# Pooling means moved from VectorE to GpSimd, and the bias tables' loads placed before the second attention's projections

### What is the reference?

```python
# first layer: z = h @ w_in gives q, k, v, f_logit, u
attn = _fox_attention(q, k, v, log_sigmoid(f_logit + b_f))   # causal, 8 heads of 64
# _multiscale_pool: group g of 128 channels, windows 2, 4, 8, 16
mean = (csp[:, 1:] - lo) / jnp.minimum(count, w)[None, :, None]
outs.append(jnp.einsum('bsc,cd->bsd', mean - ug, pool_w[g]))
pool = jnp.concatenate(outs, axis=-1) * pool_scale
x = x + g1 * (jnp.concatenate([attn, pool], axis=-1) @ w_out)
...
# second layer: neighbourhood attention on a 64-wide grid, relative bias
bias = rpb[:, row_off[None, :, None], col_off[:, None, :]]
logits = logits + bias
```

### What was edited?

Mixer: ScalarE copies each group's u into a buffer of its own and the new gpsimd function forms the means there; the products and their splitting move into FirstAttention (pool_tensor, pool_high, pool_low), behind the last scores, into banks 0 to 3. The load of pool_w is issued at the start of ScalarE's program. SecondAttention: the loads of the tables wait for the end of the normalisation (h_lo) in place of the end of the projections; the buffers that lay where the tables go (weight rooms w2, ln1_tmp, head_norm) are placed elsewhere.

```diff
-MISC = ("rms0", "mod0", "mod1", "f_turn", "F", "F_row", "pool0", "pool1", "pool2", "pool3", "mod2",
+MISC = ("rms0", "mod0", "mod1", "f_turn", "F", "F_row", "mod2",
...
-        def rooms(name, at, n):
-            return [(self.place(f"{name}{r}_hi", at + 2 * r * n, n, F32R),
-                     self.place(f"{name}{r}_lo", at + (2 * r + 1) * n, n, F32R)) for r in range(3)]
-        first, mlp = rooms("w1", 0, DC * P), rooms("w_mlp", 0, HC * P)
-        second, third = rooms("w2", 19456, DC * P), rooms("w3", 20480, DC * P)
+        def rooms(name, places, n):
+            return [(self.place(f"{name}{r}_hi", at, n, F32R), self.place(f"{name}{r}_lo", at + n, n, F32R))
+                    for r, at in enumerate(places)]
+        in_row = lambda at, n: [at + 2 * r * n for r in range(3)]
+        first, mlp = rooms("w1", in_row(0, DC * P), DC * P), rooms("w_mlp", in_row(0, HC * P), HC * P)
+        second, third = rooms("w2", (8192, 10240, 26624), DC * P), rooms("w3", in_row(20480, DC * P), DC * P)
...
-        self.pool_w = shaped(m.place("pool_w", 14336, 4 * P), 4, P)
+        m.pool_w = shaped(m.place("pool_w", 25600, 4 * P), 4, P)
-        self.u = [m.place(f"pool_u{i}", 28672 + i * T, T) for i in range(3)]
+        m.u = [m.place(f"pool_u{g}", 26624 + g * T, T) for g in range(4)]
+        self.sums = [m.place(f"pool_sum{i}", 24576 + i * T, T) for i in range(2)]
...
-        t.wait_ge(S["pool_in"], 16)
-        for g in range(4):
-            bank = misc_begin(t, m, f"pool{g}")
-            t.wait_ge(S["pooled"], g + 1)
-            t.do.matmul(bank, self.pool_w[:, g, :], self.pool_steps(g)[2], start=True, stop=True).then_inc(S["misc_ready"], 1)
         self.sum_modulation(t, 2)
...
-        self.pool(v, 0)
...
-        for g in range(4):
-            bank = misc_wait(v, m, f"pool{g}")
-            v.wait_ge(S["pooled_hi"], g + 1)
-            v.do.scalar_tensor_tensor(out=m.pooled[1][g], in0=bank, scalar=m.v("pool_scale", g),
-                                      in1=m.pooled[0][g].bitcast(F32), op0=ALU.mult, op1=ALU.subtract).then_inc(S["misc_free"], 1)
-            if g < 3:
-                self.pool(v, g + 1)
...
+    def gpsimd(self, g):
+
+        m, S = self.m, self.m.sem
         counts = shaped(m.c("pool_count"), 4, 16)
-        steps, src, other = self.pool_steps(g)
-        u = self.u[0]
-        v.wait_ge(m.column_free(n), COLUMN[n] // 3 + 1)
-        for dst, of, reach in steps:
-            v.step(v.do.tensor_tensor(dst[:, reach:], of[:, reach:], of[:, :T - reach], ALU.add))
-            v.step(v.do.tensor_copy(dst[:, 0:reach], of[:, 0:reach]))
-            v.settle()
-        v.step(v.do.scalar_tensor_tensor(out=other, in0=src, scalar=1.0 / POOL_WINDOWS[g], in1=u, op0=ALU.mult, op1=ALU.subtract))
-        v.settle()
-        v.step(v.do.tensor_tensor(other[:, 0:16], src[:, 0:16], counts[:, g, :], ALU.mult))
-        v.settle()
-        v.do.tensor_tensor(other[:, 0:16], other[:, 0:16], u[:, 0:16], ALU.subtract).then_inc(S["pooled"], 1)
+        for group in range(4):
+            n = PIECE_U + group
+            u, src, reach = m.u[group], m.u[group], 1
+            g.wait_ge(m.column_free(n), COLUMN[n] // 3 + 1)
+            g.wait_ge(S["pooled"], group)
+            while reach < POOL_WINDOWS[group]:
+                dst = self.sums[1 if src is self.sums[0] else 0]
+                g.step(g.do.tensor_tensor(dst[:, reach:], src[:, reach:], src[:, :T - reach], ALU.add))
+                g.step(g.do.tensor_copy(dst[:, 0:reach], src[:, 0:reach]))
+                g.settle()
+                src, reach = dst, 2 * reach
+            other = self.sums[1 if src is self.sums[0] else 0]
+            g.step(g.do.tensor_tensor(other[:, 0:16], src[:, 0:16], counts[:, group, :], ALU.mult))
+            g.step(g.do.tensor_scalar(other[:, 16:], src[:, 16:], 1.0 / POOL_WINDOWS[group], None, ALU.mult))
+            g.settle()
+            g.do.tensor_tensor(u, other, u, ALU.subtract).then_inc(S["pooled"], 1)
...
+        a.do.dma_start(m.pool_w, d["pool_w"].rearrange("g c d -> c g d")).then_inc(S["pool_in"], 16)
...
-        a.wait_ge(S["h_lo"], DC)
-        a.do.dma_start(self.pool_w, d["pool_w"].rearrange("g c d -> c g d")).then_inc(S["pool_in"], 16)
...
-            if done == PIECE_U:
-                self.copy_u(a, 0)
-        a.wait_ge(S["misc_free"], MISC.index("f_turn") + 1)
-        a.step(a.do.activation(self.a, self.y, ACT.Abs))
-        a.settle()
-        a.step(a.do.activation(self.a, self.a, ACT.Exp, scale=-1.0))
-        a.settle()
-        a.do.activation(self.a, self.a, ACT.Ln, bias=m.c("ones")[:, 0:1]).then_inc(S["f_exp"], 1)
+            if n == PIECE_OUT:
+                a.wait_ge(S["misc_free"], MISC.index("f_turn") + 1)
+                a.step(a.do.activation(self.a, self.y, ACT.Abs))
+                a.settle()
+                a.step(a.do.activation(self.a, self.a, ACT.Exp, scale=-1.0))
+                a.settle()
+                a.do.activation(self.a, self.a, ACT.Ln, bias=m.c("ones")[:, 0:1]).then_inc(S["f_exp"], 1)
+            if done >= PIECE_U:
+                a.wait_ge(S["piece"], done + 1)
+                a.do.activation(m.u[done - PIECE_U], m.column_bank(done), ACT.Copy).then_inc(m.column_free(done), 1)
...
+            if step == PAIRS + 1 and after_scores:
+                after_scores(t)
...
+            if n == len(UNITS) + 4 and after_scores:
+                after_scores(v)
...
-        self.core.tensor(t)
-        ready = lambda k: [(S["row_lo"], min(k + 1, TT)), (S["misc_free"], MISC.index("pool3") + 1)]
+        self.core.tensor(t, self.pool_tensor)
+        ready = lambda k: [(S["pooled_lo"], 4), (S["row_lo"], min(k + 1, TT))]
...
+    def pool_tensor(self, t):
+        m, S = self.m, self.m.sem
+        t.wait_ge(S["pool_in"], 16)
+        t.wait_ge(S["logits"], len(UNITS))
+        for g in range(4):
+            t.wait_ge(S["pooled"], g + 1)
+            t.do.matmul(m.bank[g], m.pool_w[:, g, :], m.u[g], start=True, stop=True).then_inc(S["pool_mm"], 1)
+
+    def pool_low(self, v):
+        m, S = self.m, self.m.sem
+        for g in range(4):
+            v.wait_ge(S["pooled_hi"], g + 1)
+            v.do.scalar_tensor_tensor(out=m.pooled[1][g], in0=m.bank[g], scalar=m.v("pool_scale", g), in1=m.pooled[0][g].bitcast(F32),
+                                      op0=ALU.mult, op1=ALU.subtract).then_inc(S["pooled_lo"], 1)
+
+    def pool_high(self, a):
+        m, S = self.m, self.m.sem
+        for g in range(4):
+            a.wait_ge(S["pool_mm"], 4)
+            a.do.activation(m.pooled[0][g], m.bank[g], ACT.Copy, scale=m.v("pool_scale", g)).then_inc(S["pooled_hi"], 1)
...
-        self.tmp = shaped(m.place("ln1_tmp", 25600, 4 * T), 4, T)
-        self.norm_tmp = [shaped(m.place(f"head_norm{i}", 27648 + i * 2 * T, 2 * T), 2, T) for i in range(2)]
+        self.tmp = shaped(m.place("ln1_tmp", 19456, 4 * T), 4, T)
+        self.norm_tmp = [shaped(m.place(f"head_norm{i}", 28672 + i * 2 * T, 2 * T), 2, T) for i in range(2)]
...
-        s.wait_ge(S["piece"], PIECE_V2 + 4)
-        s.wait_ge(S["normed"], 8)
+        s.wait_ge(S["h_lo"], 3 * DC)
```

More of the change, by code:

```diff
@@ L201 @@
     "slab0_in", "slab1_in", "slab2_in",
-    "pe_own", "dve_own", "act_own", "pool_own",
+    "dve_own", "act_own", "pool_own",
     "vec_turned", "vec", "x_turned", "x_even", "x_odd", "c_act", "mod_used",
@@ L207 @@
     "f_exp", "log_f",
-    "pooled", "pooled_hi", "x_final", "F_rows_mm", "F_rows_v", "F_rows_a",
+    "pooled", "pool_mm", "pooled_hi", "pooled_lo", "x_final", "F_rows_mm", "F_rows_v", "F_rows_a",
     "scores", "logits", "neg_max", "probs", "inverse", "scaled", "turned", "turned_v", "turned_a", "values",
@@ L505, in mod_slab @@
         return shaped(self.m.ring[SLAB_MOD[s] % SLABS], 2, MOD_W)
[L507 to L515, removed]
     def sync(self, s):
@@ L666, in vector @@
         self.keep_modulation(v, 2)
-    def pool(self, v, g):
+    def gpsimd(self, g):
         m, S = self.m, self.m.sem
-        n = PIECE_U + g
         counts = shaped(m.c("pool_count"), 4, 16)
-        steps, src, other = self.pool_steps(g)
-        u = self.u[0]
-        v.wait_ge(m.column_free(n), COLUMN[n] // 3 + 1)
-        for dst, of, reach in steps:
-            v.step(v.do.tensor_tensor(dst[:, reach:], of[:, reach:], of[:, :T - reach], ALU.add))
-            v.step(v.do.tensor_copy(dst[:, 0:reach], of[:, 0:reach]))
-            v.settle()
-        v.step(v.do.scalar_tensor_tensor(out=other, in0=src, scalar=1.0 / POOL_WINDOWS[g], in1=u, op0=ALU.mult, op1=ALU.subtract))
-        v.settle()
-        v.step(v.do.tensor_tensor(other[:, 0:16], src[:, 0:16], counts[:, g, :], ALU.mult))
-        v.settle()
-        v.do.tensor_tensor(other[:, 0:16], other[:, 0:16], u[:, 0:16], ALU.subtract).then_inc(S["pooled"], 1)
+        for group in range(4):
[14 more added lines that the diff above has]
+            g.do.tensor_tensor(u, other, u, ALU.subtract).then_inc(S["pooled"], 1)
@@ L772, in chunk, with tensor @@
```

(19 more changed lines are left out.)

### Where does the old version spend its time?

How to read it: one execution, slowest core, us unless ns; L and a number is a source line. 1 busy time by engine, 2 the same in 40 slices (tenths; PEclk the granted TensorE clock), 3 DMA queues, 4 the chain that set the end, 5 groups by cost and what they waited for, 6 DMA issues and landing times.

```text
span 2042.2 us, 20887 instructions
## 1 busy us (share of the span) xinstructions
PE 1713.0 (84%) x8697; PEld 1185.7 (58%) x8697; DVE 875.1 (43%) x1266; ACT 554.2 (27%) x923; POOL 140.9 (7%) x124
## 2 busy tenths in 40 slices
PE   4986888999999979478868889878688999999983
PEld 3764565788888836356648668756444444444440
DVE  5653544554355257286765545551621111111112
ACT  2222443443244143184543112221211111111110
POOL 0000000110011000210012121200000000000000
PEclk8987789999999989799988899879899999999996
DMA  9462001214422400801200000005069999999994
GB/s 369 177 241 83 0 28 55 83 49 122 128 63 75 162 0 0 172 25 43 83 0 1 1 1 1 1 1 229 24 255 386 397 390 392 387 384 391 396 367 167
DMA packets 120146, 312.87 MB, mean 153 GB/s; under 512 B 25713, under 2 KB 73841, under 8 KB 92273
## 3 DMA queue, kind: packets, MB, share of 16 engines
q1 hardware_dynamic: 101424, 235.33, 31.6%
q10 hardware_dynamic: 14016, 71.96, 8.7%
q0 software_dynamic: 4608, 4.21, 0.6%
HBM read 305.17 MB, written 18.87 MB: 159 GB/s over the span
## 4 chain that ended last, share of the span: by engine, by line
PE 70%; DVE 15%; ACT 7%; DMA 3%; issue 2%; SPq 1%; ACTq 1%; POOL 0%; DVEq 0%; POOLq 0%
PE bank L2170 11%; PE bank L146 9%; PE bank L147 9%; PE bank L148 9%; PE bank L2119 6%; PE bank L2188 5%; PE bank L1606 5%; DVE dn_conv L1465 2%; PE bank L424 1%; PE bank L823 1%; PE bank L1696 1%; PE bank L1695 1%; DVE w_lo L349 1%; DVE dn_c L1732 1%; PE bank L808 1%
## 5 line engine op out<-in xcount | busy, mean ns | idle before, releaser
L2170 PE MATMUL bank<-weight_ring,residual_T 128*64 128x512 f32 x768 | 230.4, 604 | 1.0 <-DVE indices L2366 1.0
L2415 DVE COPY y<-bank 128x512 f32<-128x512 f32 x32 | 22.1, 692 | 333.0 <-PE bank L2188 333.0
L2170 PEld LDWEIGHTS bank<-weight_ring,residual_T 128*64 128x64 f32 x768 | 69.9, 139 | 135.7 <-issue 130.8
L146 PE MATMUL bank<-mlp_hT_hi,w_mlp_hi 128*128 128x512 f32 x352 | 138.3, 393 | 9.9 <-DVE mlp_hT_lo L455 9.9
L147 PE MATMUL bank<-mlp_hT_lo,w_mlp_hi 128*128 128x512 f32 x352 | 137.6, 391 | 0.0
L148 PE MATMUL bank<-mlp_hT_hi,w_mlp_lo 128*128 128x512 f32 x352 | 137.6, 391 | 0.0
L349 DVE TENSOR_TENSOR w_mlp_lo<-weight_ring,w_mlp_hi 128x1024 fp32r<-128x1024 f32 (+1 forms) x60 | 79.8, 1332 | 134.0 <-ACT w_mlp_hi L342 134.0
L146 PE MATMUL bank<-hT_hi,w_hi 128*128 128x512 f32 (+2 forms) x272 | 115.4, 424 | 22.3 <-DVE w_lo L349 9.6
L349 DVE TENSOR_TENSOR w_lo<-weight_ring,w_hi 128x1024 fp32r<-128x1024 f32 x60 | 73.6, 1237 | 109.1 <-ACT w_hi L342 109.1
L2188 PE MATMUL bank<-expert_down,hidden 128*64 128x512 f32 x512 | 117.1, 600 | 0.5 <-ACT hidden L2474 0.5
L2170 PE MATMUL bank<-expert_up,residual_T 128*64 128x512 f32 x256 | 115.0, 603 | 0.0
(11 more groups left out here) (413 smaller groups left out, 3298.1 us busy)
## 6 DMA issues: line engine op xcount, KB each, us to landing
expert_down<-w_down_dram ACTq DMA_DIRECT2D x64, 1024.0 KB, 12.9
weight_ring<-w_gate_dram SPq DMA_DIRECT2D x48, 1024.0 KB, 6.8
weight_ring<-w_up_dram SPq DMA_DIRECT2D x48, 1024.0 KB, 11.1
weight_ring<-mod_w_dram SPq DMA_DIRECT2D x12, 2048.0 KB, 10.8
weight_ring<-w_in_dram SPq DMA_DIRECT2D x11, 2048.0 KB, 10.4
weight_ring<-ffn_up_dram SPq DMA_DIRECT2D x20, 1024.0 KB, 7.7
expert_up<-w_gate_dram SPq DMA_DIRECT2D x16, 1024.0 KB, 12.7
expert_up<-w_up_dram SPq DMA_DIRECT2D x16, 1024.0 KB, 17.0
```

The source lines that it names most:

```text
L146: t.do.matmul(out, lhs[0], rhs[0], start=first, stop=False)
L2170: last = t.do.matmul(bank[half * CAP:(half + 1) * CAP, :], src[:, k, at:at + CAP], sides[half][:, k], start=k == 0, stop=k == DC - 1)
L2415: v.do.tensor_copy(self.y[p % 2][:, 0:512], self.m.bank[3]).then_inc(sem["y_v"], 1)
```

### How fast was the old version?

| | |
|---|---|
| time, median of 3 (range) | 2048.37 us (2046.02 to 2049.4) |
| profiled execution: its own time / span | 2044.02 us / 2042.2 us |
| TensorE busy, mean granted clock | 1713.0 us (84%), 0.918 |
| VectorE / ScalarE / GpSimd busy | 875.1 / 554.2 / 140.9 us |
| chain that ended last, by engine | PE 70%, DVE 15%, ACT 7%, DMA 3%, issue 2%, SP queue 1% |

### What was predicted before the run?

One chain on one core, with TensorE waiting through pooling and table loading, was taken as the bound. 24.3 + 2 - 4 + 23.5 + 2 = 47.8 us off 2048.4 gave 2000.6; predicted 2000.5 us, between 1992 and 2009.

### What happened to the run time?

Faster: a run takes 2.3% less time than it did.

| | before | after |
|---|---|---|
| time, median (range) of 4 runs | 2047.91 us (2046.02 to 2049.4) | 1999.03 us (1993.96 to 2006.51) |
| ratio, 95% interval | | 0.9765 (0.9733 to 0.9797) |
| span of the profiled execution | 2042.2 us | 1996.8 us |
| VectorE / GpSimd busy | 875.1 / 140.9 us | 866.5 / 168.5 us |
| TensorE's mean granted clock | 0.918 | 0.929 |

A forecast was written before the change was run, and what follows sets the result against it.

The forecast's parts named there:

- The relay of the pooling: Between the forget sums and L592: a 25.0 us serial relay shrinks to a 0.7 us copy of F_row, 24.3 us less.
- The modulation and the rows of F: L592 and L913 in the mixer: L592 gains about 2 us after full-clock work, L913 stays slow at 14.00 us.
- the forecast's riskiest step: L592 and L913 do not both keep full clock; the 10.5 us that would come back were not counted on.
- The products behind the scores: End of the first attention's scores: four products and four pairs of copies before the output projection cost 4 us.
- The tables: Ahead of the second attention: transfers and additions fit into the projections, so 23.5 of 25.6 us of waiting go.
- the way to the other side: GpSimd's work slows VectorE's and table transfers delay weights, eating both gains: 50 us lost, 2051 us; slower 0.02, same 0.02.
- A warmer clock in the second attention: Start of the second attention: a warmer clock gives about 2 us more.

### Why was the prediction right?

The forecast was 2000.5 us, 47.8 us less than before; measured were 1999.03 us beside 2047.91 (49 us less) and, later, 2000.66 beside 2044.3 (44 us less). The main cause: two serial waits of TensorE are gone. In the mixer 25.0 us between the row sums of F and the third modulation, a relay over three engines, shrank to 0.66 us; ahead of the second attention a wait of 25.6 us for the bias tables shrank to 1.2 us. Each half of the change alone moved the time: with only the tables' loads issued earlier the kernel took 2022.9 us beside 2043.1, with only the pooling changed 2020.3 beside 2044.3. Point by point:

- **The relay of the pooling, 24.3 us forecast.** It was 24.4 us. But the reason holds only with an addition: GpSimd is not what saved it. With the means on VectorE, in buffers of their own and formed as each u arrives, the kernel took 1999.2 us beside 2043.1, a ratio of 0.9798, where the changed kernel had 0.9765 and 0.978, with overlapping intervals. With the means on GpSimd and the products and their splitting left in the mixer it took 2014.1 us beside 2043.1, and the relay was still 14.6 us long. What counts is that nothing on the way to the attention waits for the pooling.
- **The modulation and the rows of F, 2 us forecast for the first and none for the second.** The modulation's products went from 7.00 to 5.17 us, and the spreading of F took 14.00 us in both, at a granted clock of 0.50, although TensorE has hardly an idle moment ahead of it now. That this stretch would not warm up was the forecast's riskiest step (10.5 us), and it was read from the old trace, where 14 us of the same products had not raised the clock. In the profiled execution the row sums of F gave 1.6 us back (3.91 us for 2.35, the clock falling under them); in the four later traces that have the change's order here they took 2.36 or 2.37 us and the modulation's products 4.26 to 5.02, so that F was spread from 181.0 to 182.0 us on and not from 184.1.
- **The products behind the scores, 4 us forecast as the price.** It was 2.8 us on the chain of waits up to the output projection; from the last causal logit to the final norm of the first layer it is 452.1 us before and 455.4 after, so 3.3 us with the slower start of the projection. The forecast had the products partly in a wait of TensorE, and did not ask what they do to the clock. On the chain the four products took 3.68 us, the last high part 0.59 and the low parts 2.74 us more. Against that stand a wait of 0.6 us that they filled, 1.6 us of the attention's own last products at the higher clock, and 2.0 us of such products that now run beside the splitting. The granted clock of this stretch was 0.89 in all five traces that have the products there, and 0.54 or 0.55 in the three that have not.
- **The tables, 23.5 us forecast: the mis-sized term.** From the final norm's first write to the first logit with a table it went from 127.3 to 105.7 us, so 21.6 us. TensorE's wait shrank by 24.4 us, and 2.7 us of that came back as longer projections: GpSimd's mask additions now run beside VectorE's instructions with two operands in SBUF. The split of a weight slab's low part took up to 2.82 us for 1.23, the scaling of a normalised q or k up to 1.31 for 0.75, an addition up to 3.12 for 2.08. With the additions held until the norms were done, and the table transfers left where they were, the projections' stretch went from 52.6 back to 49.9 us. So the transfers, the other half of what the forecast had feared here, cost nothing that shows. The forecast had this mechanism, but only as the way to the other side, and charged nothing for it in the sum. The Trainium skill, "SBUF — State Buffer", section "Who interferes with whom", states it: a VectorE instruction with two SBUF inputs contends with a GpSimd instruction that reads SBUF, and one with at most one such input, outside the two-port modes, does not. By that rule the traces agree on both sides: the reciprocal, with one input, stayed at 3.35 us under the additions, and in the kernel before the logits, one of whose inputs is in PSUM, stayed at 0.67 to 0.69 us while the additions ran.
- **A warmer clock in the second attention, 2 us forecast.** From the first to the last logit it went from 59.5 to 58.7 us, 0.8 us.
- **Not in the forecast: the first attention**, 55.1 us from first to last logit before and 52.0 after. This is not the change's: with only the tables' loads issued earlier, where this code is untouched, it was 52.0 us too, and the changed kernel profiled again took 56.4. The granted clocks were 0.85, 0.92, 0.90 and 0.83 in this order: before, after, with only the tables' loads issued earlier, and the changed kernel again. "TensorE: Matmul & The Clock Gate" of the Trainium skill, part 1, calls the warm-up at a kernel's start run-variable for one and the same kernel; the two traces of the changed kernel, 4.4 us apart in this stretch, show such a variation in mid-kernel.

The sum of 47.8 us beside 45.4 us between the spans (48.9 between the medians) is thus in part luck: the tables gave 2 us less than said, the second attention 1.2 us less, and 3.1 us were lost ahead of the forget sums and in the row sums, while the first attention's clock gave 3 us that nobody had counted and the products cost 0.7 us less. What stays open is what lets the clock fall in one execution of an attention and not in another, and the +1.5 us ahead of the forget sums. The load of pool_w, now issued at the start, was not tried by itself; the forget sums began at 170.1 to 171.5 us in the five traces with the early load and at 169.1 to 170.8 in the three without, which overlap. Nor was it tried whether the products could be deferred without giving each group a buffer of its own.

### What carries over to other kernels?

When a small side branch runs through the same bank and the same three engines as the main line, give it buffers of its own and move its consumers to a place where the main line has waits anyway; which engine does its arithmetic is then a question of who is idle, and may not matter. Loads that depend on nothing but a free room belong ahead of the stage that they feed. The GpSimd work behind them has a price where VectorE has instructions with two SBUF operands, here 2.7 us; holding it back took that price away, but the whole kernel was not measurably faster for it (ratio 0.9787, beside 0.9765 and 0.978): in its trace the attention took 62.5 us for 58.7, for a reason that stays open. A gain of a few microseconds in a stretch with waits in it is believed only once it is known how much the same stretch varies between executions of code that did not change, here by 4 us.

### What did the runs show of the hardware?

- Eight products of 8 rows by 512 columns kept TensorE busy for 14.00 us, and its granted clock was 0.50 throughout in each of the eight traces of this study. It rose under the attention's products that follow (1.00 from 205 to 225 us in the trace after).
- With both engines reading two SBUF operands, VectorE and GpSimd slowed each other: in the changed kernel the three scalings of q or k that met GpSimd's additions took 1.16 to 1.31 us for 0.75, less than the 2.08 us of an addition more, and the additions 2.32 us (median) for 2.08.
- GpSimd took 24.5 us for means that VectorE made in 10; its multiplication of 128x496 by a constant took 1.45 us, longer than its additions of 128x504 to 128x511 (median 1.04 us) and its subtraction of 128x512 (1.27 us).
- The same code, between the same two logits of the first attention, took 52.0 us at a granted clock of 0.92 and 56.4 us at 0.83.
